# Two-layer decoder with product-key experts: every expert row streamed instead of the chosen rows gathered

## The edit

The gathers are gone. The arrays are laid out for the kernel before it starts, so that each weight tile and each tile of U or V is one contiguous load of 1 MiB (128 partitions x 2048 floats); all pass through one ring of four buffers in a fixed order. For U, a tile holds 128 experts, and TensorE makes their dots with all 256 tokens; ScalarE writes the gelu of them into W (128 x 32768 floats), for all experts and tokens. VectorE builds for each token two one-hot matrices over its 128 slots, one by the first half of the expert's index, one by the second half and scaled with the gate. Their product on TensorE is the gate of every expert, and VectorE multiplies it into W, in a first part for 96 of the 128 first indices during the last 32 U tiles, and a second for the other 32 during the first V tiles. For V, TensorE sums over all experts, W against the tiles, 512 columns at a time. Both blocks go through each stage together: the mixers are no longer spread over expert phases, and the norm's scaling is done by a product with a diagonal.

```diff
-RING = 8
-WSLOTS = 4
-SHARED = {1: 24, 3: 24, 5: 24}
-DVE_COLS = 1024
+RING = 4
+STREAM = [("qkv", 12), ("gate", 24), ("out0", 16), ("wq0", 16), ("u0", 128), ("v0", 128),
+          ("in1", 8), ("uq", 6), ("out1", 16), ("wq1", 16), ("u1", 128), ("v1", 128), ("last", 1)]
+SPLIT = 96
+REST = NKEY - SPLIT
+GROUP = 4
+GROUPS = T // GROUP
+GATE_EXP_PAIR = 16
+TURN_TILE = 48
+GROUPS_A_TILE = 3
...
-                    pool.indirect_dma_start(ring[:, n % RING, :], None, table,
-                                            bass.IndirectOffsetOnAxis(eidx[:, b, n:n + 1], 0)
-                                            ).then_inc(landed[n % RING], 16)
...
-                V.tensor_tensor_reduce(out=junk, in0=ring[:, s % RING, :],
-                                       in1=last_h if phase == 6 else H[:, b, :], scale=1.0, scalar=0.0,
-                                       op0=ALU.mult, op1=ALU.add, accum_out=to).then_inc(ring_free, 1)
...
-                V.scalar_tensor_tensor(out=acc, in0=ring[:, s % RING, 0:cols], scalar=weight, in1=acc,
-                                       op0=ALU.mult, op1=ALU.add).then_inc(ring_free, 1)
...
-            def weigh_part(phase):
-
-                n0 = SHARED[phase]
-                for n in range(n0, SLOTS):
-                    k = shared_before(phase, n)
-                    pe.wait_ge(diag_ready, k + 1)
-                    pe.wait_ge(landed[n % RING], landings(phase, n))
-                    for c in range(2):
-                        at = DVE_COLS + c * CH
-                        last = nc.tensor.matmul(bank(4 + c), diag[k % DIAGS], ring[:, n % RING, at:at + CH],
-                                                start=(n == n0), stop=(n == SLOTS - 1))
-                    last.then_inc(pe_freed, 1)
...
@@ SyncE @@
+            n = 0
+            for name, count in STREAM:
+                cols = 2 * IN1_COLS if name == "in1" else D
+                for i in range(count):
+                    if n >= RING:
+                        sp.wait_ge(ring_done, n - RING + 1)
+                    src = norm_final.partition_broadcast(P) if name == "last" else sources[name][i]
+                    sp.dma_start(ring[:, n % RING, 0:cols], src).then_inc(ring_loaded[n % RING], 16)
+                    n += 1
...
@@ ScalarE, inside experts(layer) @@
+                for j in range(NKEY // 2):
+                    act.wait_ge(ring_done, first_tile(f"u{layer}") + 2 * j + 2)
+                    if j == 32:
+                        act.wait_ge(slots_copied, 2 * layer + 2)
+                    nc.scalar.activation(W[:, 2 * j * T:(2 * j + 2) * T], bank(4 + j % 4), ACT.Gelu
+                                         ).then_inc(d_copied, 1)
+                    if j == GATE_EXP_PAIR:
+                        act.wait_ge(best_ready, layer + 1)
+                        nc.scalar.activation(gate, gate, ACT.Exp).then_inc(gexp_done, 1)
...
@@ TensorE @@
+            def put_gates(layer, j):
+                second = j >= GROUPS
+                i0, width = (SPLIT, REST) if second else (0, SPLIT)
+                if second:
+                    m, at = GROUPS + (j - GROUPS) // 4, (j - GROUPS) % 4 * GROUP * REST
+                    first = (j - GROUPS) % 4 == 0
+                else:
+                    m, at, first = j, 0, True
+                base = (GROUPS + GROUPS // 4) * layer
+                if first and m >= 4:
+                    pe.wait_ge(g_put, base + m - 3)
+                pe.wait_ge(hot_ready, 2 * GROUPS * layer + j + 1)
+                for t in range(GROUP):
+                    last = nc.tensor.matmul(bank(m % 4)[:, at + t * width:at + (t + 1) * width], hot2[:, j % 2, t, :],
+                                            hot1[:, j % 2, t * width:(t + 1) * width], start=True, stop=True)
+                last.then_inc(g_done, 1)
+
+            def experts(layer):
+                n = first_tile(f"wq{layer}")
+                for g in range(2 * PEER_H):
+                    h = g // 2
+                    if g % 2 == 0 and h >= 2:
+                        pe.wait_ge(q_copied, 8 * layer + h - 1)
+                    t = tile(n)
+                    for k in range(KC):
+                        last = nc.tensor.matmul(bank(h % 2)[:, (g % 2) * T:(g % 2 + 1) * T], t[:, k * P:(k + 1) * P],
+                                                HT[:, k, :], start=(k == 0), stop=(k == KC - 1))
+                    last.then_inc(ring_done, 1)
+                    n += 1
+                    if g % 2 == 0 and h:
+                        key_scores(layer, h - 1)
+                for i in range(NKEY):
+                    if i == TURN_TILE:
+                        pe.wait_ge(routed, layer + 1)
+                        for c in range(2):
+                            for b in range(NB):
+                                last = nc.tensor.transpose(bank(0)[:, (2 * c + b) * P:(2 * c + b + 1) * P],
+                                                           half_i[:, c, b, :], ident[:, :])
+                        last.then_inc(slots_turned, 1)
+                        for b in range(NB):
+                            last = nc.tensor.transpose(bank(1)[:, b * P:(b + 1) * P], gate[:, b, :], ident[:, :])
+                        last.then_inc(slots_turned, 1)
+                    if i >= SPLIT:
+                        if i == SPLIT:
+                            pe.wait_ge(slots_copied, 2 * layer + 2)
+                        for j in range(2 * (i - SPLIT), 2 * (i - SPLIT) + 2):
+                            put_gates(layer, j)
+                    if i % 2 == 0 and i >= 8:
+                        pe.wait_ge(d_copied, 64 * layer + i // 2 - 3)
+                    t = tile(n)
+                    for k in range(KC):
+                        last = nc.tensor.matmul(bank(4 + i // 2 % 4)[:, (i % 2) * T:(i % 2 + 1) * T],
+                                                t[:, k * P:(k + 1) * P], HT[:, k, :], start=(k == 0), stop=(k == KC - 1))
+                    last.then_inc(ring_done, 1)
+                    n += 1
+                    if i == 0:
+                        key_scores(layer, PEER_H - 1)
+                pe.wait_ge(g_put, (GROUPS + GROUPS // 4) * layer + GROUPS)
+                for q in range(4):
+                    if q == 0:
+                        pe.wait_ge(d_copied, 64 * layer + 62)
+                    if q == 1:
+                        pe.wait_ge(d_copied, 64 * layer + 64)
+                    if q >= 2:
+                        pe.wait_ge(x_added, 16 * layer + 8 + 2 * q - 2)
+                    for s in range(32):
+                        if q == 0:
+                            for j in range(GROUPS_A_TILE * s, min(GROUPS_A_TILE * (s + 1), GROUPS)):
+                                put_gates(layer, GROUPS + j)
+                            if s == SPLIT // 4:
+                                pe.wait_ge(d_copied, 64 * layer + 64)
+                                pe.wait_ge(g_put, (GROUPS + GROUPS // 4) * (layer + 1))
+                        t = tile(n)
+                        for k in range(4):
+                            i = 4 * s + k
+                            for b in range(NB):
+                                last = nc.tensor.matmul(bank(4 + 2 * (q % 2) + b), W3[:, i, b * P:(b + 1) * P],
+                                                        t[:, k * CH:(k + 1) * CH], start=(i == 0), stop=(i == NKEY - 1))
+                        last.then_inc(ring_done, 1)
+                        n += 1
+                pe.wait_ge(x_added, 16 * layer + 16)
...
@@ TensorE: the norm @@
+            def rows(n):
+                pe.wait_ge(diag_ready, 2 * (n + 1))
+                for i in range(8):
+                    for k in range(2):
+                        for b in range(NB):
+                            kk = 2 * i + k
+                            last = nc.tensor.matmul(bank(i)[:, k * T + b * P:k * T + (b + 1) * P],
+                                                    X[:, b, kk * P:(kk + 1) * P], diag[:, b, :], start=True, stop=True)
+                    last.then_inc(ht_done, 1)
+                pe.wait_ge(ht_act, 4 * (n + 1))
+                pe.wait_ge(ht_dve, 4 * (n + 1))
...
@@ VectorE @@
+            def rows(n):
+                norm_root(n)
+                diagonals(diag_ready)
+                if n == 0:
+                    dve.wait_ge(consts_loaded, 16)
+                for i in range(1, 8, 2):
+                    dve.wait_ge(ht_done, 8 * n + i + 1)
+                    for k in range(2):
+                        last = V.tensor_scalar(HT[:, 2 * i + k, :], bank(i)[:, k * T:(k + 1) * T], gain(n, 2 * i + k),
+                                               None, ALU.mult)
+                    last.then_inc(ht_dve, 1)
...
+            def build(layer, j):
+                if j >= 2:
+                    dve.wait_ge(g_done, 2 * GROUPS * layer + j - 1)
+                second = j >= GROUPS
+                i0, width = (SPLIT, REST) if second else (0, SPLIT)
+                t0 = GROUP * (j % GROUPS)
```

(150 more changed lines are left out.)

2003 lines of the change are left out of this document (628 added, 1375 removed).

## The computation

```python
def rms_norm(x, g):
    y = x * rsqrt(mean(x * x, -1) + EPS)
    return y * g
def peer_ffn(h, w_q, sub_keys, u, v):           # u, v: 16384 x 2048 f32
    ...
        q = (xb @ w_q).reshape(BLOCK, PEER_HEADS, 2, PEER_HALF)     # 128 tokens, 8 heads
        s = jnp.einsum('thcd,hcnd->thcn', q, sub_keys).astype(jnp.float32)
        top_s, top_i = lax.top_k(s, PEER_TOPK)                      # 16 of 128, both halves
        cand_s = top_s[:, :, 0, :, None] + top_s[:, :, 1, None, :]
        cand_i = top_i[:, :, 0, :, None] * PEER_N_KEYS + top_i[:, :, 1, None, :]
        best_s, best_j = lax.top_k(cand_s.reshape(BLOCK, PEER_HEADS, -1), PEER_TOPK)
        eidx = jnp.take_along_axis(cand_i.reshape(BLOCK, PEER_HEADS, -1), best_j, axis=-1)
        g = jax.nn.softmax(best_s, axis=-1)
        ue = u[eidx]
        ve = v[eidx]
        act = jax.nn.gelu(jnp.einsum('thkd,td->thk', ue, xb).astype(jnp.float32), approximate=False)
        return jnp.einsum('thk,thkd->td', (g * act).astype(ve.dtype), ve)
    ...
def reference(...):                             # 256 tokens, D_MODEL = 2048
    for layer in range(2):
        x = even_mixer(x, ...) if layer % 2 == 0 else odd_mixer(x, ...)
        x = x + peer_ffn(rms_norm(x, g_ffn), wq, keys, u, v)
    return rms_norm(x, norm_final)
```

## Where the time went without the edit

| quantity | value |
|---|---|
| median of 3 executions | 3243.91 us (3242.81 to 3244.43) |
| span of the profiled execution | 3241.4 us |
| mean granted TensorE clock | 0.803 of full speed |
| TensorE matmul busy | 1680.0 us, 52% |
| VectorE busy | 2391.5 us, 74% |
| GpSimd busy | 1560.5 us, 48% |
| read from device memory | 1315.49 MB |
| gathers (queue 0) | 1074.86 MB, 80.0% of the DMA engines' time |

### One profiled run, no edit

One profiled execution on the slowest core, in us unless ns is written; L12 is line 12 of the kernel. 1 busy time (PEld: TensorE's weight loads), 2 busy tenths in 40 slices (PEclk: granted clock), 3 DMA queues, 4 the chain that ended last, 5 costly groups with the idle time before them and its releaser, 6 DMA issues.

```text
span 3241.4 us, 18093 instructions
## 1 busy us (share of the span) xinstructions
PE 1680.0 (52%) x5283; PEld 834.3 (26%) x5283; DVE 2391.5 (74%) x2787; ACT 337.8 (10%) x799; POOL 1560.5 (48%) x1044
## 2 busy tenths in 40 slices
PE   8996797462777652745477663647277700000000
PEld 5956243121222321322122232422122200000000
DVE  1219955668776779676877579776977599999998
ACT  1110020000111011110011101110111100000000
POOL 0204532347665647344666546544766633333332
PEclk9998999786999875878799986779699955555555
DMA  9689999999999999999999999999999999999997
GB/s 332 244 286 412 420 419 421 422 420 421 422 421 420 414 413 418 421 411 422 416 421 421 418 412 411 421 421 418 412 422 421 421 422 422 422 421 422 422 422 325
DMA packets 215807, 1318.80 MB, mean 407 GB/s; under 512 B 23520, under 2 KB 23584, under 8 KB 70816
## 3 DMA queue, kind: packets, MB, share of 16 engines
q0 software_dynamic: 147728, 1074.86, 80.0%
q1 hardware_dynamic: 67984, 242.81, 19.0%
HBM read 1315.49 MB, written 2.10 MB: 406 GB/s over the span
## 4 chain that ended last, share of the span: by engine, by line
issue 33%; POOL 26%; DMA 23%; PE 12%; DVE 3%; ACT 1%; POOLq 0%; DVEq 0%; SPq 0%; PEldq 0%; ACTq 0%
POOL ring L549 26%; DMA ring<-in_peer_v,eidx 12%; DMA ring<-in_peer_u,eidx 6%; PE ps L1072 4%; PE ps L872 3%; PE ps L856 3%; DMA HT<-in_peer_wq 2%; DMA PR<-in_w_in 2%; PE ps L1009 2%; DVE X L1555 1%; DMA ring<-in_w_in 1%; DVE kdup L1546 1%; PE ps L951 0%; PE ps L1097 0%; PE ps L955 0%
## 5 line engine op out<-in xcount | busy, mean ns | idle before, releaser
L549 POOL DMA_INDIRECT ring<-in_peer_u,eidx x512 | 768.5, 1501 | 947.8 <-DVE dots L1546 787.9
L1546 DVE CUSTOM_DVE_ANT_0 kdup<-ring,H 128x2048 bf16<-128x2048 f32 x384 | 880.0, 2292 | 292.8 <-DMA ring<-in_peer_u,eidx 285.9
L549 POOL DMA_INDIRECT ring<-in_peer_v,eidx x512 | 769.1, 1502 | 561.2 <-DVE ps L1555 186.7
L1555 DVE SCALAR_TENSOR_TENSOR X<-ring,wgt,X 128x1024 f32<-128x1024 f32 (+1 forms) x384 | 570.1, 1485 | 254.1 <-DMA ring<-in_peer_v,eidx 243.8
L1072 PE MATMUL ps<-ring,KT 128*128 128x512 f32 x624 | 310.0, 622 | 244.1 <-DMA ring<-in_peer_v,eidx 181.3
L1072 PE MATMUL ps<-ring,A 128*128 128x512 f32 x624 | 304.9, 611 | 93.1 <-ACT A L667 50.8
L1555 DVE SCALAR_TENSOR_TENSOR ps<-ring,wgt,ps 128x2048 f32<-128x2048 f32 x127 | 299.1, 2355 | 15.8 <-DMA ring<-in_peer_v,eidx 1.3
L1546 DVE CUSTOM_DVE_ANT_0 kdup<-ring,ps 128x2048 bf16<-128x2048 f32 x128 | 292.8, 2287 | 21.1 <-DMA ring<-in_peer_u,eidx 15.4
L1072 PEld LDWEIGHTS ps<-ring,KT 128*128 128x128 f32 x624 | 108.6, 193 | 443.5 <-issue 280.4
L835 PE MATMUL ps<-ident,gainT 128*128 128x128 f32 x160 | 21.2, 296 | 322.4 <-DVE wgt L1601 319.1
L1072 PEld LDWEIGHTS ps<-ring,A 128*128 128x128 f32 x624 | 105.7, 189 | 292.4 <-ACT A L667 133.7
(11 more groups left out here) (325 smaller groups left out, 1942.0 us busy)
## 6 DMA issues: line engine op xcount, KB each, us to landing
ring<-in_w_in SPq DMA_DIRECT2D x17, 2048.0 KB, 12.9
PR<-in_peer_wq SPq DMA_DIRECT2D x30, 1024.0 KB, 16.1
PR<-in_w_out SPq DMA_DIRECT2D x24, 1024.0 KB, 13.5
PR<-in_w_in SPq DMA_DIRECT2D x24, 768.0 KB, 14.2
ring<-in_w_out SPq DMA_DIRECT2D x8, 2048.0 KB, 9.8
A<-in_peer_wq SPq DMA_DIRECT2D x15, 1024.0 KB, 16.1
A<-in_w_out SPq DMA_DIRECT2D x12, 1024.0 KB, 12.6
MT<-in_peer_wq SPq DMA_DIRECT2D x9, 1024.0 KB, 16.1
```

The costliest lines, as they stand in the source:

```text
L549: pool.indirect_dma_start(ring[:, n % RING, :], None, table, bass.IndirectOffsetOnAxis(eidx[:, b, n:n + 1], 0)).then_inc(landed[n % RING], 16)
L1546: V.tensor_tensor_reduce(out=junk, in0=ring[:, s % RING, :], in1=last_h if phase == 6 else H[:, b, :], scale=1.0, scalar=0.0, op0=ALU.mult ...
L1555: V.scalar_tensor_tensor(out=acc, in0=ring[:, s % RING, 0:cols], scalar=weight, in1=acc, op0=ALU.mult, op1=ALU.add).then_inc(ring_free, 1)
```

## Measured

The edit cost 50.3% of the run time.

The changed kernel takes 4873.48 us (median of 4 executions, 4870.4 to 4884.69) against 3244.17 us before: 1.503 times as long, 95% interval 1.5005 to 1.5048.

What follows compares the result with a forecast made beforehand. TensorE was taken to bound the kernel: 2,200 us of tiles, 100 of gates, 60 of attention and other matmuls, idle terms of 25, 50 and 75, and 30 for gate building, about 2,540 us; predicted 2,545 us, range 2,455 to 2,680.

Steps and rivals of the forecast that it cites:

- a tile at 3.50 us: TensorE's matmuls on each 1 MiB tile: 4,096 moving columns, at 0.437 us per 512-column matmul, take 3.50 us.
- 626 tiles at 2,200 us: All U, V and weight tiles passing through TensorE: 626 of them at 3.50 us each give 2,200 us.
- The gates: Gate products on TensorE: 1,024 narrow matmuls at about 0.1 us each add 100 us.
- 30 us of waits: Building and placing gates on VectorE is close to TensorE's pace, so 30 us are added for both layers.
- Attention, turning, key scores and index: TensorE's other matmuls, besides tiles and gates: another 60 us.
- The bytes: DMA loads: every U and V row is read once a layer, 626 tiles of 1 MiB, 656 MB.
- DMA stops being the bound and TensorE takes over: Whole kernel: loads take about 1,560 us at 420 GB/s, below TensorE's 2,200 us for tiles.
- VectorE's price for a group of four gates: Gate building: a group of four tokens costs VectorE about 2.3 us, against 2.2 us on TensorE.
- TensorE's idle time: TensorE idle: start and end 25 us, norms 50, layer 1 key choice and softmax 75; gate building adds 30.
- The clock: TensorE's granted clock: feared lower for long stretches, though the earlier dense stretch kept 0.8 to 1.0.
- That rival: TensorE at clock 0.5 throughout: 2,200 us become 4,400, the whole about 4,700 us; slower had chance 0.025.
- The way to the other side: Strongest route to a slower kernel: TensorE, busy over 90% of the span, granted its lower clock; slower 0.025.

## Looking back

### Why the prediction was wrong

**The cause.** The changed kernel is slower because it computes the expert stages as dense float32 products, and a float32 matmul costs TensorE 0.43 us for 256 columns and 0.88 us for 512: 7.0 us for each 1 MiB tile, where the load of the tile needs 2.5 us. The 512 expert tiles make 3580 of the 4883 us of the profiled span. When both expert products read only the upper 16 bits of the same data, as bfloat16, and nothing else was changed, the kernel took 2609.32 us, 0.80 of the kernel before. With every second matmul of the U tiles left out, in float32, it took 3977.27 us, 896 us less. With a ring of two buffers in place of four it took 4877.05 us, the same.

**The step that failed.** The forecast priced a tile at 3.50 us, from "thirty-two 512-column matmuls took 14.00 us", and so 626 tiles at 2,200 us. The 14.00 us were read rightly and the unit was wrong: the 32 were records, and the profile keeps two records for each float32 matmul of the program. The trace of the kernel before could have told it. Its output projection of the first block has 8 loads of 2 MiB, each used by 8 matmuls, 64 in all; the group has 128 records:

```profile
L856 PE MATMUL ps<-ring,MT 128*128 128x512 f32 x128 | 56.4, 595 | 1.4 <-PE ps L856 0.9 <-ACT MT L649 0.5
```

The pace of a 512-column record was the same before and after (0.437 and 0.439 us), so the price of a tile was too low by a factor of two: 3580 us for the expert tiles, and 797 us for the 114 weight tiles (223.8 + 220.2 + 169.7 + 82.6 us of query, output, gate and first input projection, and 101 us of the two input projections of layer 1). With 7.0 us a tile the same sum would have given 4380 us for the tiles and about 4,720 us in all.

The Trainium skill states the background ("FP8 and Floating Point Precision", section "TensorE Precision Notes"): a true float32 product takes four passes through the array. The runs agree: 0.43 us for 256 columns is 1.7 ns a column, four cycles at the 2.4 GHz that the granted clock of 1.0 stands for.

**The smaller terms.** The gates (products of two one-hot matrices for each token) were forecast as 1,024 narrow matmuls of 0.1 us, 100 us, and 30 us of waits. Measured: 2048 records and 255.5 us of busy time; with building, multiplying and placing of the gates left out the kernel took 4583.59 us, 290 us less. The two records for a matmul are a factor of two of this; the rest is that a record took 0.12 to 0.13 us, for 96 columns (123.0 us for 1024) as for 32 (132.5 us). Their weight loads are busy for 255.7 us, which suggests that these set the pace; no run separates it. Attention, turning, key scores and index were forecast at 60 us, and the matmuls besides tiles and gates took 141 us.

**What was right.** The bytes: 656 MB forecast, 665.03 MB moved. That DMA stops being the bound and TensorE takes over: 97% of the chain that ended last are TensorE's. VectorE's price for a group of four gates: 2.3 us forecast; 4 x 340 + 550 + 550 ns = 2.46 us measured. TensorE's idle time was forecast too high, 150 us plus 30, for 110 us measured. The clock: the forecast feared a long stretch at the lower level, and the mean granted clock was 0.985. That rival's price, about 4,700 us at half the clock, comes near the measured time only because it is a factor of two as well; its mechanism did not occur. The way to the other side was looked for in the clock, at chance 0.025, while the real one lay in the reading of a count.

**Where the time came from, against the kernel before.** Gathering took 1074.86 MB at about 421 GB/s, 2553 us, and the matmuls over all experts 3580 us: 1027 us more. The remaining 614 us (1642 us in all) are what no longer hides. Before, the 3241 us less 2553 left 688 us, of which the 242.81 MB of weight loads take 577 us at 421 GB/s, as an estimate; the matmuls of projections, attention and routing ran beside loads and gathers. After, TensorE itself is the bound, so they stand in line with the experts: 797 us of weight tiles, 255 us of gates, 141 us of other matmuls and 110 us of idle time, 1303 us for the 688 of before. The split is worked out from busy times and the DMA rate, not from a run of its own.

Whether streaming all rows can win is thus a matter of the type. In bfloat16 the tiles are bound by loads where no gates are built, at 420 GB/s for half of the bytes. A version that rounds the tiles to float16 on ScalarE and keeps projections, attention and routing in float32 took 2799.69 us; with the one-hot matrices in float16 too 2660.36 us, and with a quarter of the copies on GpSimd 2647.16 us, 0.817 of the kernel before.

### What to carry to other kernels

Before a price is taken from a group of matmuls, count the matmuls in the loop of the program and hold them against the "x" of the row; where they differ, price the matmul of the program and not the record. A dense product over all experts in place of a gather trades bytes for columns of TensorE: compare the columns of a tile, in float32 at the 1.7 ns each measured here, with the load of the same tile before anything else, here 7.0 us against 2.5 us. And when TensorE becomes the bound, everything that it did beside another bound is added at its full length.

### What the runs showed of the hardware that was not expected

- Copies from float32 to float16 with an output step of two halves took ScalarE 2486 ns for 2048 columns and 1913 ns for 1536, a difference of 1.12 ns an element; a gelu of 512 columns took 597 ns into float32 and 746 ns into the float16 halves. Whether the step or the type does it was not separated.
- VectorE's one-hot product of 128 columns, with two operands per partition, hardly gained from 16-bit types: 340 ns in float32, 312 ns in float16. Beside GpSimd's copies it took 331 ns.
- 16-bit operands at a step of two halves still pass TensorE at about one column a cycle: 16 bfloat16 matmuls of 256 columns took 1.98 us, 0.124 us each, where 256 cycles at 2.4 GHz are 0.107 us. Their weight loads took 96 ns, those of float32 records 190 ns.
